# No stage ends from merge to feed-forward, rows of x loaded to the sums, and twelve feed-forward tiles in a new order

**Trace summary.** One profiled execution on the slowest core, in us unless ns is written; L12 is line 12 of the kernel. 1 busy time (PEld: TensorE's weight loads), 2 busy tenths in 40 slices (PEclk: granted clock), 3 DMA queues, 4 the chain that ended last, 5 costly groups with the idle time before them and its releaser, 6 DMA issues.

```text
span 2925.8 us, 48862 instructions; the slowest of 8 cores (2919.9 to 2925.8 us)
## 1 busy us (share of the span) xinstructions
PE 2561.2 (88%) x16544; PEld 1288.1 (44%) x16544; DVE 1280.6 (44%) x2696; ACT 1174.3 (40%) x1482; POOL 773.9 (26%) x1457
## 2 busy tenths in 40 slices
PE   4977789888899799999979777798879987999997
PEld 2344454454344344444434454544444433444443
DVE  4745444256345611211674545343653364122227
ACT  2348793277222511011432587814762244110112
POOL 1124341122112700010640434302321155001008
PEclk9969899999999899999997798999989998999999
DMA  8420002310234353051552200024003534223212
GB/s 187 57 30 2 2 2 30 47 20 2 22 36 102 87 76 40 5 76 23 161 134 40 30 2 2 2 35 60 2 1 33 54 107 84 38 29 46 38 15 116
DMA packets 183328, 136.99 MB, mean 47 GB/s; under 512 B 98992, under 2 KB 167856, under 8 KB 182576
## 3 DMA queue, kind: packets, MB, share of 16 engines
q0 software_dynamic: 164592, 70.27, 20.8%
q1 hardware_dynamic: 18496, 63.59, 6.9%
HBM read 183.64 MB, written 16.78 MB: 68 GB/s over the span
## 4 chain that ended last, share of the span: by engine, by line
PE 69%; DVE 12%; ACT 8%; issue 5%; POOL 2%; DMA 2%; DVEq 1%; ACTq 0%; POOLq 0%; SPq 0%
PE ps L505 16%; PE ps L1454 11%; PE ps L1459 10%; PE ps L1474 10%; ACT PT L863 7%; PE ps L1108 4%; PE ps L798 3%; PE ps L1092 2%; PE ps L598 2%; PE ps L1273 2%; PE ps L1028 2%; PE ps L1267 2%; PE ps L1365 2%; DVE ac L1183 1%; DMA xf<-x 1%
## 5 line engine op out<-in xcount | busy, mean ns | idle before, releaser
L863 ACT ACTIVATE PT<-ps 128x1024 bf16<-128x1024 f32 (+1 forms) x496 | 437.9, 932 | 116.6 <-PE ps L798 113.9
L1489 ACT ACTIVATE sgt<-ps 128x512 bf16<-128x512 f32 x176 | 105.2, 598 | 648.3 <-PE ps L1454 648.3
L1510 DVE TENSOR_TENSOR AT<-ps,sgt 128x512 bf16<-128x512 f32 x176 | 121.7, 692 | 502.1 <-PE ps L1459 502.1
L1454 PE MATMUL ps<-h1T,wgub 128*128 128x512 bf16 x1408 | 336.0, 382 | 3.4 <-ACTq L498 3.4
L1459 PE MATMUL ps<-h1T,wgub 128*128 128x512 bf16 x1408 | 334.6, 381 | 0.0
L1474 PE MATMUL ps<-WDN,AT 128*128 128x512 bf16 x1408 | 306.8, 379 | 0.0
L1140 ACT ACTIVATE DT<-ps 128x1024 bf16<-128x1024 f32 (+1 forms) x288 | 261.5, 984 | 88.4 <-PE ps L1092 87.4
L505 PE MATMUL ps<-xT,mwbuf 128*128 128x512 bf16 x1024 | 236.0, 384 | 2.4 <-SPq L498 2.4
L1108 PE MATMUL ps<-VD,DT 128*128 128x129 bf16 x2176 | 194.2, 232 | 38.8 <-DVE ac L1183 21.8
L884 POOL TENSOR_SCALAR_AFFINE_SELECT PT<-PT 128x128 bf16<-128x128 bf16 x512 | 142.6, 304 | 297.8 <-ACT PT L863 294.3
L1454 PEld LDWEIGHTS ps<-h1T,wgub 128*128 128x128 bf16 x1408 | 138.3, 98 | 171.5 <-issue 7.2
(11 more groups left out here) (189 smaller groups left out, 3309.3 us busy)
## 6 DMA issues: line engine op xcount, KB each, us to landing
wgub<-wgu POOLq DMA_DIRECT2D x44, 512.0 KB, 6.0
xf<-x SPq DMA_DIRECT2D x32, 512.0 KB, 5.6
xt<-x SPq DMA_DIRECT2D x32, 512.0 KB, 3.8
out<-z2acc SPq DMA_DIRECT2D x32, 512.0 KB, 2.8
WDN<-wdn POOLq DMA_DIRECT2D x44, 256.0 KB, 13.3
mwbuf<-wgm POOLq DMA_DIRECT2D x32, 256.0 KB, 5.9
wbuf<-wn POOLq DMA_DIRECT2D x20, 256.0 KB, 8.6
dwbuf<-wd POOLq DMA_DIRECT2D x20, 256.0 KB, 4.7
```

The source lines that it names most:

```text
L863: act.activation(out=PT[n % NPT][:, 0:st["width"]], in_=ps[:, b:b + 2, :].rearrange("p a b -> p (a b)")[:, 0:st["width"]], func=AF.Exp, sc ...
L1454: mm = pe.matmul(pb(b), lhsT=wgub[j % 3][:, k, 0:128], rhs=h1T[:, k, cs], start=k == 0, stop=k == 7)
L1489: act.activation(out=sgt[n % 2][:], in_=pb(2 * (n % 3)), func=AF.Silu).then_inc(*tick("sgt", (s, half, n)))
L1510: dve.tensor_tensor(out=AT[:, jj, tg * 512:(tg + 1) * 512], in0=pb(2 * (n % 3) + 1), in1=sgt[n % 2][:], op=ALU.mult).then_inc(*tick("AT", ...
```

**Starting point.**

| what | value |
|---|---|
| time, median of 3 runs | 2928.86 us (2926.93 to 2930.91) |
| the profiled execution's own time | 2927.27 us |
| its span on the slowest core | 2925.8 us |
| spans of the 8 cores | 2919.9 to 2925.8 us |
| PE busy | 2561.2 us (88%) |
| DVE, ACT, POOL busy | 1280.6, 1174.3, 773.9 us |
| chain that ended last | PE 69%, DVE 12%, ACT 8%, issue 5%, POOL 2%, DMA 2% |

**Task.**

```python
def layer_norm(x, g, b):
    ...
    return ((xf - mu) * lax.rsqrt(var + LN_EPS) * g + b).astype(x.dtype)

def hybrid_mixer(...):
    ...   # two branches of attention: y_a, y_b
    gm = jax.nn.sigmoid(g_merge).reshape(B, S, 2, D)
    merged = gm[:, :, 0] * (y_a @ w_branch_a) + gm[:, :, 1] * (y_b @ w_branch_b)
    return merged @ w_o

def swiglu(x, w_gate_up, w_down):
    g, u = jnp.split(x @ w_gate_up, 2, axis=-1)
    return (jax.nn.silu(g) * u) @ w_down

def reference(...):
    ...
        h = layer_norm(DEEPNORM_ALPHA * h + mix, ln1_g[l], ln1_b[l])
        h = layer_norm(DEEPNORM_ALPHA * h + swiglu(h, w_gate_up[l], w_down[l]), ln2_g[l], ln2_b[l])
```

**Change tried.** The four waits of all engines between mg and wo and between wo and ff are taken out, and waits on single tiles stand in their place. Rows of x are loaded straight into their place in z2acc, which holds the sums; eight of the sixteen loads are issued during mg, and the layer norm works there in place. The tile order in z2acc is rotated by three, so that the first eight lie outside what mg still uses. Output tiles use a ring of two pairs of banks instead of three. The first twelve gate/up tiles of the first half come in a new order, by row group. Seven of them are placed inside wo: six after the steps 8, 9, 12, 13, 16 and 17, the seventh ahead of the last transposes. The loads of WDN wait for the last output tile and its gain, and the buffer of weight block 0 comes free at the tenth gate/up tile instead of the fourth, that of block 1 at the eleventh, that of block 2 at the twelfth.

```diff
+FF_HEAD = [(0, 0), (1, 0), (0, 1), (1, 1), (0, 2), (1, 2), (2, 0), (2, 1), (2, 2), (0, 3), (1, 3), (2, 3)]
+
+FF_AFTER = [8, 9, 12, 13, 16, 17]
+
+
+def ff_tile(half, m):
+
+    if half:
+        return m // 4, m % 4, m % 3
+    jj, tg = FF_HEAD[m] if m < len(FF_HEAD) else (m // 4, m % 4)
+    return jj, tg, 2 if m < 4 else (m + 1) % 3
+
+
+def ff_last(half, jj):
+    return FF_HEAD.index((jj, 3)) if half == 0 and jj < 3 else 4 * jj + 3
...
-    region("wo0", 36, 68)
-    xt = [place("wo0", f"xt{i}", [128, DM], F32) for i in range(3)]
-    zt = [place("wo0", f"zt{i}", [128, DM], F32) for i in range(4)]
     hbf = [place("wo0", f"hbf{i}", [128, DM], BF16) for i in range(2)]
-    region("ff1", 164, 195)
+    region("ff1", 164, 186)
+    region("ff3", 187, 191)
     region("ff2", 195, 207.5)
...
+    def z(tt):
+        return z2acc[:, (tt + 3) % NTT, :]
...
-        end_stage(pe, "pe", s, "mg")
-        end_stage(act, "act", s, "mg")
-        end_stage(dve, "dve", s, "mg")
...
     def pool_mg(s):
         for m in range(2, 8):
             mg_weights(s, m)
         for j in range(3):
             ff_weights(s, j)
-        end_stage(pool, "pool", s, "mg")
+
+    def z_load(s, tt):
+
+        if tt >= 8:
+            sp.wait_ge(*at("zt", (s, tt - 8)))
+        sp.dma_start(out=z(tt), in_=x_rows(s, tt)).then_inc(*land(f"xz{tt % 8}", (s, tt)))
 
     def sp_mg(s):
-        end_stage(sp, "sp", s, "mg")
+        for tt in range(8):
+            z_load(s, tt)
 
...
     def pe_wo(s):
         def turn(t_):
             i = t_ % 2
+            if t_ == 0:
+                pe.wait_ge(*at("mt1", (s, 31)))
             pe.wait_ge(*at("hbf", (s, t_)))
             if t_ >= 2:
                 pe.wait_ge(*at("h1T", (s, t_ - 2)))
@@ -1353,11 +1378,15 @@
                                   identity=ident[:])
             mm.then_inc(*tick("hpose", (s, t_)))
 
-        for tt in range(NTT + 3):
+        for tt in range(NTT + 2):
             if tt < NTT:
-                b = 2 * (tt % 3)
-                if tt >= 3:
-                    pe.wait_ge(*at("zt", (s, tt - 3)))
+                b = 2 * (tt % 2)
+                if tt >= 2:
+                    pe.wait_ge(*at("zt", (s, tt - 2)))
+                elif tt == 0:
+                    pe.wait_ge(*at("mt1", (s, 30)))
+                if tt % 4 == 0:
+                    pe.wait_ge(*at("mtd", (s, 28 + tt // 4)))
                 for hf in range(2):
                     if tt == 0:
                         pe.wait_ge(*at(f"wo{hf}", s))
@@ -1367,7 +1396,10 @@
                 mm.then_inc(*tick("wo", (s, tt)))
             if tt >= 3:
                 turn(tt - 3)
-        end_stage(pe, "pe", s, "wo")
+            if tt in FF_AFTER:
+                pe_ff_tile(s, 0, FF_AFTER.index(tt))
+        pe_ff_tile(s, 0, len(FF_AFTER))
+        turn(NTT - 1)
 
     def act_wo(s):
         for tt in range(NTT + 3):
@@ -1377,34 +1409,37 @@
                 act.wait_ge(*at("lnh", (s, "wo", t_)))
                 if t_ >= 2:
                     act.wait_ge(*at("hpose", (s, t_ - 2)))
-                act.copy(out=hbf[t_ % 2][:], in_=z2acc[:, t_, :]).then_inc(*tick("hbf", (s, t_)))
+                act.copy(out=hbf[t_ % 2][:], in_=z(t_)).then_inc(*tick("hbf", (s, t_)))
             if tt < NTT:
-                ln_level(zt[tt % 4][:], rstd[tt % 4], key)
+                ln_level(z(tt), rstd[tt % 4], key)
+            if tt == NTT + 2:
+                act_ff_tile(s, 0, len(FF_AFTER))
             if tt >= 3:
                 t_ = tt - 3
                 act.wait_ge(*at("hpose", (s, t_)))
                 act.copy(out=h1T[:, :, t_ * 128:(t_ + 1) * 128],
                          in_=pbf(6 + t_ % 2).rearrange("p (k t) -> p k t", k=8)).then_inc(*tick("h1T", (s, t_)))
-        end_stage(act, "act", s, "wo")
+            if tt in FF_AFTER:
+                act_ff_tile(s, 0, FF_AFTER.index(tt))
 
     def dve_wo(s):
         for tt in range(NTT + 2):
             key = (s, "wo", tt)
             if tt < NTT:
-                b = 2 * (tt % 3)
-                z = zt[tt % 4]
-                dve.wait_ge(*at(f"xt{tt % 3}", (s, tt)))
+                b = 2 * (tt % 2)
+                halves = z(tt).rearrange("p (a b) -> p a b", a=2)
+                dve.wait_ge(*at(f"xz{tt % 8}", (s, tt)))
                 dve.wait_ge(*at("wo", (s, tt)))
-                dve.scalar_tensor_tensor(out=z[:].rearrange("p (a b) -> p a b", a=2),
-                                         in0=xt[tt % 3][:].rearrange("p (a b) -> p a b", a=2), scalar=ALPHA,
-                                         in1=ps[:, b:b + 2, :], op0=ALU.mult, op1=ALU.add).then_inc(*tick("zt", (s, tt)))
+                dve.scalar_tensor_tensor(out=halves, in0=halves, scalar=ALPHA, in1=ps[:, b:b + 2, :], op0=ALU.mult,
+                                         op1=ALU.add).then_inc(*tick("zt", (s, tt)))
                 dve.wait_ge(*at("zt", (s, tt)))
-                ln_stats(z, st6[tt % 2], mv[tt % 4], key)
+                ln_stats(z(tt), st6[tt % 2], mv[tt % 4], key)
             if tt >= 2:
                 if tt == 2:
                     dve.wait_ge(*at("lnb", s))
-                ln_shift(zt[(tt - 2) % 4][:], lnb, z2acc[:, tt - 2, :], (s, "wo", tt - 2))
-        end_stage(dve, "dve", s, "wo")
+                ln_shift(z(tt - 2), lnb, z(tt - 2), (s, "wo", tt - 2))
+            if tt in FF_AFTER:
+                dve_ff_tile(s, 0, FF_AFTER.index(tt))
 
     def pool_wo(s):
         pool.wait_ge(*at("lng", s))
@@ -1412,23 +1447,45 @@
             if tt < NTT:
                 ln_factors(mv[tt % 4], rstd[tt % 4], (s, "wo", tt))
             if tt:
-                ln_gain(zt[(tt - 1) % 4][:], lng, (s, "wo", tt - 1))
-        end_stage(pool, "pool", s, "wo")
+                ln_gain(z(tt - 1), lng, (s, "wo", tt - 1))
 
     def sp_wo(s):
-        for tt in range(NTT):
-            if tt >= 3:
-                sp.wait_ge(*at("zt", (s, tt - 3)))
-            sp.dma_start(out=xt[tt % 3][:], in_=x_rows(s, tt)).then_inc(*land(f"xt{tt % 3}", (s, tt)))
-            if tt == 0:
-                sp.dma_start(out=lnb[:], in_=D["ln1_b"]).then_inc(*land("lnb", s))
-        end_stage(sp, "sp", s, "wo")
+        sp.wait_ge(*at("brb", (s, 31)))
+        sp.dma_start(out=lnb[:], in_=D["ln1_b"]).then_inc(*land("lnb", s))
+        for tt in range(8, NTT):
+            if tt == 13:
+                sp.wait_ge(*at("mtd", (s, 31)))
+            z_load(s, tt)
 
     def ff_weights(s, j):
         if j >= 3:
-            pool.wait_ge(*at("ffu", (s, (j - 3) // 11, (j - 3) % 11 * 4 + 3)))
+            half, jj = divmod(j - 3, 11)
+            pool.wait_ge(*at("ffu", (s, half, ff_last(half, jj))))
         pool.dma_start(out=wgub[j % 3][:], in_=D["wgu"][:, :, j * 256:(j + 1) * 256],
                        max_dma_last_dim=2048).then_inc(*land(f"wgub{j % 3}", (s, j)))
+
+    def pe_ff_tile(s, half, m):
+        jj, tg, pair = ff_tile(half, m)
+        j, b, cs = 11 * half + jj, 2 * pair, slice(tg * 512, (tg + 1) * 512)
+        before = {1: 0, 2: 1, 3: 2, 4: 3}.get(m, m - 3) if half == 0 else m - 3
+        if tg == 0:
+            pe.wait_ge(*at(f"wgub{j % 3}", (s, j)))
+        if half == 0 and m < len(FF_HEAD):
+            pe.wait_ge(*at("h1T", (s, 4 * tg + 3)))
+        if half and m < 3:
+            pe.wait_ge(*at("z2", (s, 0, 12 + m)))
+        elif half == 0 and m in (5, 6):
+            pe.wait_ge(*at("zt", (s, 9 + m)))
+        elif before >= 0:
+            pe.wait_ge(*at("sgt", (s, half, before)))
+        for k in range(8):
+            mm = pe.matmul(pb(b), lhsT=wgub[j % 3][:, k, 0:128], rhs=h1T[:, k, cs], start=k == 0, stop=k == 7)
+        mm.then_inc(*tick("ffg", (s, half, m)))
+        if before >= 0 and not (half == 0 and m in (5, 6)):
+            pe.wait_ge(*at("AT", (s, half, before)))
+        for k in range(8):
+            mm = pe.matmul(pb(b + 1), lhsT=wgub[j % 3][:, k, 128:256], rhs=h1T[:, k, cs], start=k == 0, stop=k == 7)
+        mm.then_inc(*tick("ffu", (s, half, m)))
 
...
+            for m in range(0 if half else len(FF_AFTER) + 1, 44):
+                pe_ff_tile(s, half, m)
...
-                    pe.wait_ge(*at("AT", (s, half, 41 + (tt + 1) % 3)))
+                    pe.wait_ge(*at("AT", (s, half, 41 + (tt + half) % 3)))
...
+    def act_ff_tile(s, half, m):
+        b = 2 * ff_tile(half, m)[2]
+        act.wait_ge(*at("ffg", (s, half, m)))
+        if m >= 2:
+            act.wait_ge(*at("AT", (s, half, m - 2)))
+        act.activation(out=sgt[m % 2][:], in_=pb(b), func=AF.Silu).then_inc(*tick("sgt", (s, half, m)))
...
+    def dve_ff_tile(s, half, m):
+        jj, tg, pair = ff_tile(half, m)
+        dve.wait_ge(*at("sgt", (s, half, m)))
+        dve.wait_ge(*at("ffu", (s, half, m)))
+        if half:
+            dve.wait_ge(*at("dn", (s, 0, 4 * tg + 3)))
+        dve.tensor_tensor(out=AT[:, jj, tg * 512:(tg + 1) * 512], in0=pb(2 * pair + 1), in1=sgt[m % 2][:],
+                          op=ALU.mult).then_inc(*tick("AT", (s, half, m)))
...
```

(38 more changed lines are left out.)

**Effect.** Change in run time: -0.41%.

| what | before | after |
|---|---|---|
| undisturbed executions | 2926.93 to 2930.91 us | 2916.30 and 2917.24 us |
| the profiled execution's own time | 2927.27 us | 2916.30 us |
| its span on the slowest core | 2925.8 us | 2914.4 us |
| spans of the 8 cores | 2919.9 to 2925.8 us | 2907.4 to 2914.4 us |
| PE busy | 2561.2 us | 2566.9 us |

The ratio after to before is 0.9959, with a 95% interval from 0.9941 to 0.9976: the kernel became faster by 12 us, where 36 were forecast. Two of the four executions after took 3191 and 3234 us, at a granted clock of 0.81 to 0.84 on one die or on both, and are left out of the ratio, as such executions are in the experiments.

The account below looks back on a forecast made before the run. TensorE idles about 31 of 94.0 us, the layer norm setting the middle's pace; seven gate/up tiles (24.2 us) go into idle time. Gain 19 us per sequence, 38 in two, less 2 for weight block 3: 2893 us, range 2883 to 2905.

Parts of the forecast that it names:

- What bounds the kernel there: Last merge matmul to first feed-forward matmul: TensorE works 62.7 of 94.0 us, about 31 idle, 23.9 of it waiting for hbf.
- The ends of the stages and the early rows of x: Stage ends idle 2.1 and 1.7 us; with x there early the first turn comes at 934 us instead of 936.7.
- the first eight tiles keep the old pace: First eight output tiles, first sequence: the layer norm's old pace stays, 11.3 tiles in 55 us or 4.9 us each.
- from step 8 TensorE itself sets the pace: Output projection with inserted gate/up tiles: from step 8 TensorE, no longer the layer norm, was to set the pace.
- two waits of about 3.5 us remain at the end: End of the output projection, first sequence: two waits of about 3.5 us were still laid out.
- the eighth gate/up tile starts near 1019: First sequence: the eighth gate/up tile starts near 1019 instead of near 1038, 19 us gained per sequence.
- The layout: The predicted timeline of the first sequence, from the first turn at 934 us to the eighth gate/up tile near 1019.
- The strongest way to a slower kernel: Layer norm held behind gate/up products, 3.45 us per inserted tile, weight block 10 us late; near 2940 us; slower 0.03.
- the likeliest case: Whole kernel: 2893 us predicted, with 0.94 for faster by over 0.2%.
- weight block 3 comes late: Weight block 3, asked for only after the tenth gate/up tile and needed 6.9 us later: 2 us taken off the gain.

**Why the direction was right and the size wrong.**

The kernel became faster by 12 us (ratio 0.9959), not by 36. The main cause that the runs show is the place of the inserted Silu on ScalarE; with it moved, 14.2 of the missing 26.6 us came back. A gate/up tile was put between output tiles, its Silu behind the layer norm's levelling of the same step, and VectorE's product, which waits for the Silu, ahead of the next output tile's sum. So sum, statistics, POOL's factors, levelling, copy, Silu, product and next sum make one loop of 8.79 us, longer than TensorE's 7.35 us of work per such step, and after two such steps the transposes (the turns, which read the normalised tile hbf) wait about 4 us again. With the Silu alone moved ahead of the norm work, TensorE's order untouched, the stretch from the last merge matmul to the eighth gate/up tile went from 115.9 and 113.5 us in the two sequences to 107.6 and 107.6, and the kernel to 0.9875 of the kernel before (0.978 to 0.9971). With six of the seven tiles taken out again, all else as in the change, it was 115.7 and 114.4 us: the six insertions had brought next to nothing, while with the Silu moved they bring 14.9 us (230.1 less 215.2 in both sequences).

Point by point:

- What bounds the kernel there. Said: about 31 us of the 94 us between the last merge matmul and the first gate/up tile are idle, mostly turns that wait for hbf. Right, and the same in both sequences (23.8 us of waits for hbf, median of the cores). TensorE's work there, as forecast, adds up to 16 x 3.46 + 16 x 0.45 = 62.6 us, not 62.7, which changes nothing.
- The ends of the stages and the early rows of x. Said: the first turn comes 16.4 us after the last merge matmul instead of 19.1. Measured 16.6. With the six tiles taken out, the rest of the change brought 12.0 us over two sequences, nearly all of the gain measured. In the first sequence of core 5 little of it was the early rows: the turn of tile 14 started 88.6 us after the last merge matmul instead of 89.6. The other 4.2 us were gained behind that turn, where the wait at the end of the stage is gone and one gate/up tile stands ahead of the last transposes; these two were not parted.
- Said: the first eight tiles keep the old pace. Nearly: in the first sequence one output tile behind the first turn took 5.30 us instead of 3.62, on core 5 at a granted clock of 0.67 from 934 to 938 us, 1.7 us that the sum did not have. In the second sequence four of the eight cores lost this, four did not.
- Said: from step 8 TensorE itself sets the pace, two waits of about 3.5 us remain at the end, and the eighth gate/up tile starts near 1019. This is the step that failed. From the last merge matmul that is 101.4 us, and 115.9 and 113.5 were measured; the missing 14.5 and 12.1 us are 26.6 us, somewhat more than the 24 us between forecast and result. The layout let each Silu and each product run when its operands were ready, but both engines take them where they stand. The Trainium skill, "TensorE: Matmul & The Clock Gate", section "Step-by-step: what each phase is for", says that PE is the only engine that reorders; this trace agrees for ScalarE, whose Silu began at 975.69 us, 6.5 us after its gate matmuls had ended, right behind the levelling and the copy. The Silu's place alone accounts for 14.2 of the 26.6 us. Another 1.7 us is the clock at the start of the first sequence. The rest, some 10 us, was not parted by an experiment. With the Silu moved, core 5 still shows in the first sequence 9.6 us of waits for hbf from step 11 on, where two of 3.5 us were laid out: the turns after steps 11 and 15 wait 1.69 us each and one late turn 4.28 us. That turn and the gate/up tile behind it run in part at the low clock and take about 1.5 us more.
- The strongest way to a slower kernel named the same mechanism, VectorE and ScalarE holding the norm back in order, with each tile delaying a turn by its whole 3.45 us, a weight block some 10 us late and an end near 2940 us. The mechanism came true and gave back all of the filled idle time but 0.7 us; it cost no more than that, and the weight block was not late by that much. It should have been part of the likeliest case. That the direction was still right is owed to the rest of the change.
- Said: weight block 3 comes late and costs 2 us in both sequences together. On core 5 PE waited 2.2 us for a weight block, once, in the second sequence; six other cores waited 0.9 to 2.9 us in all and one never. Right in size.
- ScalarE's table load for the Silu was not in the sum. It took 1.28 us, at 965.26 us between the first copy and the first Silu, once per sequence; the sum of output tile 9 came 10.7 us after that of tile 8, the next one 8.79 us later. Before, the same load stood at 1015.31 us, where TensorE did not wait for it. What it cost in time was not tested. The Trainium skill, "ScalarE: Activation LUTs", section "What ACT_TABLE_LOAD costs", gives about 1283 ns for the load and 1380 ns for a drain with it; the trace agrees on the load and shows no such drain here, since the load began right behind the copy (which ended at 965.24 us) and the Silu 1.30 us after the load did.

**What to carry to other kernels.**

When work of a later stage is put into the idle time of one engine, lay its companion steps on the other engines in their program order too, and close every loop (here sum, factors, levelling, Silu, product, next sum) before taking the idle time as filled; here the loop, not the sum of busy time, gave the pace. Put the short step that only waits for TensorE (the Silu) ahead of the steps that wait for a long chain, and leave a product that frees banks ahead of the next wait if the next tile uses the same banks: with the Silu and the product both moved, the two stretches took 227.0 us instead of the 215.2 us with the Silu alone. A cheap control is the same kernel with nothing inserted: here it showed that six inserted tiles had moved the waits and not removed them.

**What the hardware showed that was not expected.**

The length of a gap did not tell by itself whether the clock falls. Before, on core 5, a wait of 3.01 us was followed by a turn of 0.61 us at a granted clock of 1.00. After, a wait of 2.62 us in the same place was followed by a clock of 0.67 from 934 to 938 us, and the output tile behind it took 5.30 us instead of 3.62. In the first sequence this is so on all eight cores. In the second the first turn waited 2.62 or 2.63 us on all eight as well, but only on four of them, core 5 among them, was the output tile behind it slow. The first turn and the output tile behind it on core 1 and on core 5, second sequence, after:

```profile
2364.75 0.61 PE L1377 MATMUL ps<-ident,hbf 128*128 128x128 bf16 x8 [2.63 <-ACT hbf L1412]
2365.20 3.62 PE L1394 MATMUL ps<-WO,MT 128*128 128x512 bf16 x16
...
2365.59 0.61 PE L1377 MATMUL ps<-ident,hbf 128*128 128x128 bf16 x8 [2.62 <-ACT hbf L1412]
2366.03 5.30 PE L1394 MATMUL ps<-WO,MT 128*128 128x512 bf16 x16
```

VectorE's addition of the layer norm's shift (L1366) took 3.28 us at 1019.15, where two multiplications of POOL ran back to back from 1016.70 to 1021.35, and 1.20 to 1.25 us in the other rows of the stage. The kernel before shows the same at the end of wo, 3.28 us. That POOL's work is the cause was not tested.
